# The final norm and the mixer norm of a two-block transformer as a factor on the input projection's outputs, in one block with the feed-forward stage before it

**Profiler page.** One profiled execution on the slowest core, in us unless ns is written; L12 is line 12 of the kernel. 1 busy time (PEld: TensorE's weight loads), 2 busy tenths in 40 slices (PEclk: granted clock), 3 DMA queues, 4 the chain that ended last, 5 costly groups with the idle time before them and its releaser, 6 DMA issues. The chain is left out here.

```text
span 2750.0 us, 35301 instructions
## 1 busy us (share of the span) xinstructions
PE 2462.6 (90%) x14376; PEld 1762.8 (64%) x14376; DVE 1189.1 (43%) x1741; ACT 856.7 (31%) x1305; POOL 29.7 (1%) x57
## 2 busy tenths in 40 slices
PE   5988798999999979899899997988797889999986
PEld 2872387888888866577688885755686653333322
DVE  2598235552355231574563653554424242222223
ACT  3210235331233141483542433454434231100001
POOL 0000000000000001100000000000000000000000
PEclk7998798999999999899899998999899989999998
DMA  5138311121122125001232232110131439999996
GB/s 223 54 95 281 157 47 46 62 82 56 54 65 80 55 102 236 26 1 62 75 105 88 93 114 72 58 45 24 54 123 46 161 130 412 412 408 411 412 415 243
DMA packets 93557, 390.88 MB, mean 142 GB/s; under 512 B 9072, under 2 KB 33904, under 8 KB 65264
## 3 DMA queue, kind: packets, MB, share of 16 engines
q1 hardware_dynamic: 93424, 388.97, 38.1%
HBM read 380.22 MB, written 2.10 MB: 139 GB/s over the span
## 5 line engine op out<-in xcount | busy, mean ns | idle before, releaser
L259 DVE TENSOR_TENSOR WLO<-RAW,WHI 128x1024 fp32r<-128x1024 f32 (+3 forms) x226 | 279.2, 1236 | 769.8 <-ACT WHI L248 769.8
L277 PE MATMUL PS<-XNH,WHI 128*128 128x512 f32 (+1 forms) x1856 | 579.2, 357 | 35.4 <-DVE WLO L259 15.9
L277 PE MATMUL PS<-XNH,WLO 128*128 128x512 f32 (+1 forms) x1856 | 575.4, 355 | 0.0
L277 PE MATMUL PS<-XNL,WHI 128*128 128x512 f32 (+1 forms) x1856 | 574.9, 354 | 0.0
L248 ACT ACTIVATE WHI<-RAW 128x1024 fp32r<-128x1024 f32 (+3 forms) x226 | 241.5, 1068 | 947.6 <-PE PS L277 921.4
L277 PEld LDWEIGHTS PS<-XNH,WHI 128*128 128x128 f32 x1856 | 315.7, 190 | 93.6 <-DVE WLO L259 26.0
L277 PEld LDWEIGHTS PS<-XNL,WHI 128*128 128x128 f32 x1856 | 315.7, 190 | 50.0 <-issue 0.9
L277 PEld LDWEIGHTS PS<-XNH,WLO 128*128 128x128 f32 x1856 | 315.7, 190 | 49.7
L2346 PE MATMUL PS<-RAWM,XS 128*64 128x512 f32 x912 | 216.3, 602 | 19.3 <-DMA RAWM<-experts 18.4
L277 PE MATMUL PS<-HH,WHI 128*128 128x512 f32 (+1 forms) x528 | 158.5, 354 | 0.1
L277 PE MATMUL PS<-HL,WHI 128*128 128x512 f32 (+1 forms) x528 | 158.3, 353 | 0.0
(11 more groups left out here) (303 smaller groups left out, 2730.4 us busy)
## 6 DMA issues: line engine op xcount, KB each, us to landing
RAWM<-experts SPq DMA_DIRECT2D x171, 1024.0 KB, 15.9
ADAW<-ada SPq DMA_DIRECT2D x48, 1024.0 KB, 8.0
RAW<-up SPq DMA_DIRECT2D x88, 512.0 KB, 3.3
RAW<-down SPq DMA_DIRECT2D x32, 704.0 KB, 4.1
X<-experts SPq DMA_DIRECT2D x21, 1024.0 KB, 18.3
RAW<-pw SPq DMA_DIRECT2D x24, 512.0 KB, 3.4
V<-V SPq DMA_DIRECT2D x64, 101.0 KB, 2.7
RAW<-qkv SPq DMA_DIRECT2D x12, 512.0 KB, 3.4
```

The source lines that it names most:

```text
L259: dve.tensor_tensor(prog.WLO[:, at % SPLITS, 0:to.length], prog.RAW[:, at % RAWS, 0:to.length], f32(prog.WHI[:, at % SPLITS, 0:to.length]) ...
L277: last = pe.matmul(prog.PS[:, to, a:b], w, x[:, k, a:b], start=(k == 0 and n == 0), stop=(k == g.k - 1 and n == 2))
```

**Starting point.**

| | us |
|---|---|
| time before, median of 3 runs | 2765.64 |
| lowest and highest of the 3 | 2764.26, 2772.83 |
| profiled execution, its own time | 2751.97 |
| span of the profiled execution | 2750.0 |
| TensorE (PE) matmul busy | 2462.6 (90%) |
| VectorE (DVE) busy | 1189.1 (43%) |
| ScalarE (ACT) busy | 856.7 (31%) |
| granted TensorE clock, mean | 0.943 |

**Task.**

```python
# end of the first block
    h_lat = h_lat + g2 * conv_ffn(b_lat, ffn_w_up[i], ffn_w_dw[i], ffn_b_dw[i], ffn_w_down[i])
...
    return rmsnorm(h_lat, final_g)

# start of the second block
def rms_norm(x, g):
    xf = x.astype(jnp.float32)
    y = xf * lax.rsqrt(jnp.mean(xf * xf, axis=-1, keepdims=True) + RMS_EPS)
    return (y * g.astype(jnp.float32)).astype(x.dtype)
...
        h = rms_norm(x, g_mix[l])
        u = h @ w_in[l]
        u_f, u_q, u_kv, u_kr = jnp.split(u, IN_SPLITS, axis=-1)
        y_f = fourier_mix(u_f, w_fourier[l])
        y_a = mla_attention(u_q, u_kv, u_kr, cos, sin, g_q_lat[l], w_q_up[l], g_kv_lat[l], w_kv_up[l])
        x = x + jnp.concatenate([y_f, y_a], axis=-1) @ w_out[l]
```

**Change tried.** The final norm r1 = rsqrt(mean(x^2) + eps), and the mixer norm of its result, are one number per token, so they can stand behind the linear projection. Beside the lower units of the second group, chunk by chunk, ScalarE makes XNH as X times the product of both gains (GAINS) and squares X and X times the first gain; VectorE makes XNL and adds the squares up (SUMX). `w_in` multiplies these parts. TensorE sums SUMX over the partitions after unit 0, both roots are found on 128 x 128 elements, and after unit 2 they are spread; VectorE then evicts each unit of w_in with the product of both factors (RSTD), which ScalarE did before without a factor, and rescales X by the first norm two chunks at a time. The memory tokens are loaded at the start of the feed-forward stage. The first two units of w_in are no longer interleaved chunk by chunk. The block of `rescale` and the boundary between the feed-forward stage and `mixing_input` are gone; `mixing_input` now returns a set of functions that `conv_ffn` calls. What is not shown is the same code in another place.

```diff
-def conv_ffn(prog, ups, downs, layer, segments, gate, before):
+def conv_ffn(prog, ups, downs, layer, segments, gate, before, follow=None):
...
-        HH, HL = reg.take("HH", [P, HID, TOK], F32R), reg.take("HL", [P, HID, TOK], F32R)
+        HH, HL = reg.take("HH", [P, HID, tok], F32R), reg.take("HL", [P, HID, tok], F32R)
...
+        after = follow and follow(psum_free, 2 * per)
...
+            if after is not None:
+                after.prepare_sync(sp)
             for grp in range(2):
                 run_units(sp, ups[grp].n, lambda i, s: load_ahead(prog, sp, ups[grp], i, s))
                 run_units(sp, downs[grp].n, lambda i, s: load_ahead(prog, sp, downs[grp], i, s))
+            if after is not None:
+                after.on_sync(sp)
+        if after is not None:
+            @block.gpsimd
+            def _(pool):
+                after.on_gpsimd(pool)
...
+            def down(grp, i, s):
+                split_hi_ahead(prog, act, downs[grp], i, s)
+                if grp == 1 and after is not None:
+                    after.chunk_on_scalar(act, 4 * i + s)
             norm.on_scalar(act)
             prog.use_table_of(act, ACT.Silu)
             for grp in range(2):
                 run_units(act, ups[grp].n, lambda i, s: up(grp, i, s))
-                run_units(act, downs[grp].n, lambda i, s: split_hi_ahead(prog, act, downs[grp], i, s))
+                run_units(act, downs[grp].n, lambda i, s: down(grp, i, s))
+            if after is not None:
+                after.on_scalar(act)
...
+                if grp == 1 and after is not None:
+                    after.chunk_on_vector(dve, u)
             dve.nop().then_inc(psum_free, 4)
+            if after is not None:
+                after.prepare_vector(dve)
             for grp in range(2):
                 dve.nop().then_inc(hid_lo[grp], 2)
             norm.on_vector(dve)
             for grp in range(2):
                 run_units(dve, ups[grp].n, lambda i, s: up(grp, i, s))
                 run_units(dve, downs[grp].n, lambda i, s: down(grp, i, s))
+            if after is not None:
+                after.on_vector(dve)
...
+            if after is not None:
+                after.on_tensor(pe)
...
-            if out is None:
-                sp.dma_start(prog.X[:, :, LAT:TOK], prog.dram["memT"]).then_inc(loaded, 16)
-                sp.wait_ge(loaded, 16)
-                return
...
+def mixing_input(prog, w_in, q_up, kv_up, psum_free, base):
...
+    def kept(v):
+        return 4 + base + v + 1
...
+    X, XNH, XNL = prog.X, prog.XNH, prog.XNL
+    final, mix = prog.prm3("final_1", 1), prog.prm3("g_mix", 2)
+    def prepare_sync(sp):
+        sp.dma_start(X[:, :, LAT:TOK], prog.dram["memT"]).then_inc(mem_landed, 16)
+    def prepare_vector(dve):
+        dve.tensor_tensor(prog.GAINS[:], final, mix[:, :, 0:1], ALU.mult).then_inc(gains, 1)
+    def chunk_on_scalar(act, k):
+        if k == 0:
+            act.wait_ge(gains, 1)
+        act.wait_ge(psum_free, kept(k - KD))
+        act.activation(XNH[:, k, 0:LAT], X[:, k, 0:LAT], ACT.Copy, scale=prog.GAINS[:, k, :]).then_inc(x_hi, 1)
+        if k >= 2:
+            act.wait_ge(x_summed, max(k - 2, 1))
+        act.activation(SQX[:, k % 2, 0, :], X[:, k, 0:LAT], ACT.Square)
+        act.activation(SQX[:, k % 2, 1, :], X[:, k, 0:LAT], ACT.Square, scale=final[:, k, :]).then_inc(x_squared, 1)
+    def chunk_on_vector(dve, k):
+        if k >= 1:
+            low_and_sums(dve, k - 1)
+    def low_and_sums(dve, k):
+        dve.wait_ge(x_hi, k + 1)
+        dve.scalar_tensor_tensor(XNL[:, k, 0:LAT], X[:, k, 0:LAT], prog.GAINS[:, k, :], f32(XNH[:, k, 0:LAT]),
+                                 ALU.mult, ALU.subtract).then_inc(x_lo, 1)
+        if k >= 1:
+            dve.wait_ge(x_squared, k + 1)
+            if k >= 2:
+                dve.wait_ge(x_summed, k - 1)
+            dve.tensor_tensor(SUMX[:], SQX[:, 0, :, :] if k == 1 else SUMX[:], SQX[:, k % 2, :, :], ALU.add).then_inc(x_summed, 1)
+    def on_sync(sp):
+        sp.wait_ge(prog.unit_done, w_in.base)
...
+            pe.wait_ge(rescaled, KD)
...
+            pe.wait_ge(rstd_kept, 1)
...
+        def sum_squares():
+            pe.wait_ge(x_summed, KD - 1)
+            for n in range(2):
+                last = sum_blocks(prog, pe, sums[:, n, :], lambda a, b: SUMX[:, n, a:b], LATENT, True, True)
+            last.then_inc(stats, 1)
+        def spread_roots():
+            pe.wait_ge(both_ready, 1)
+            for n in range(2):
+                last = spread_blocks(prog, pe, upper(n), ROOTS[:, n, :], LATENT)
+            last.then_inc(wide, 1)
+        for u in range(w_in.n):
+            multiply(prog, pe, w_in, u // 4, u % 4, XNH, XNL, LATENT, psum_free, base,
+                     (lambda k: pe.wait_ge(x_lo, k + 1)) if u == 0 else None)
+            if u == 0:
+                sum_squares()
+            if u == 2:
+                spread_roots()
+            if u == 3:
+                mix_matrix()
+            if u == 6:
+                sum_latents()
+            if u == 7:
+                spread_latents()
+            if u == 8:
+                rotate(0)
...
+            if v == 0:
+                act.wait_ge(stats, 1)
+                act.activation(ROOTS[:, 0, :], sums[:, 0, :], ACT.Sqrt, bias=prog.EPSC[:, 0:1]).then_inc(first_root, 1)
+                act.wait_ge(second, 1)
+                act.activation(ROOTS[:, 1, :], ROOTS[:, 1, :], ACT.Sqrt, bias=prog.EPSC[:, 0:1]).then_inc(second_root, 1)
+            if v == 2:
+                act.wait_ge(wide, 1)
+                act.activation(RSTD[:], upper(1), ACT.Copy).then_inc(rstd_kept, 1)
+            if v in (3, 4, 5):
+                for k in range(2 * v - 6, min(2 * v - 4, 5)):
+                    act.wait_ge(psum_free, kept(k))
+                    act.activation(SQ[:, k, :], U[:, k, :], ACT.Square).then_inc(squared, 1)
+            if v >= first_q:
                 act.wait_ge(prog.unit_done, g.base + u + 1)
-                if v < 5:
-                    act.activation(SQ[:, v, :], PS[:, v % 4, 0:LAT], ACT.Square).then_inc(squared, 1)
+                act.wait_ge(psum_free, kept(v - 1))
                 to, by = dest(v)
                 if v == first_q + 2:
                     act.wait_ge(tables_done, 2)
                 act.activation(to, PS[:, v % 4, 0:LAT], ACT.Copy, scale=by).then_inc(psum_free, 1)
...
+        def invert_roots():
+            dve.wait_ge(first_root, 1)
+            mean = Steps(dve, narrow)
+            mean.did(dve.reciprocal(ROOTS[:, 0, :], ROOTS[:, 0, :]))
+            mean.wait()
+            mean.did(dve.tensor_tensor(ROOTS[:, 1, :], sums[:, 1, :], ROOTS[:, 0, :], ALU.mult))
+            mean.wait()
+            dve.tensor_tensor(ROOTS[:, 1, :], ROOTS[:, 1, :], ROOTS[:, 0, :], ALU.mult).then_inc(second, 1)
+            dve.wait_ge(second_root, 1)
+            mean.did(dve.reciprocal(ROOTS[:, 1, :], ROOTS[:, 1, :]))
+            mean.wait()
+            dve.tensor_tensor(ROOTS[:, 1, :], ROOTS[:, 1, :], ROOTS[:, 0, :], ALU.mult).then_inc(both_ready, 1)
+        def keep_input(v):
+            to, by = dest(v)
+            dve.wait_ge(prog.unit_done, w_in.base + v + 1)
+            dve.scalar_tensor_tensor(to, PS[:, v % 4, 0:LAT], by, RSTD[:], ALU.mult, ALU.mult).then_inc(psum_free, 1)
+        def rescale_chunk(k):
+            dve.scalar_tensor_tensor(X[:, k, 0:LAT], X[:, k, 0:LAT], final[:, k, :], upper(0), ALU.mult, ALU.mult).then_inc(rescaled, 1)
+        low_and_sums(dve, KD - 1)
+        for v, (g, u) in enumerate(units_of):
+            split_lo_ahead(prog, dve, g, u // 4, u % 4)
+            if v == 0:
+                invert_roots()
+            if v == 2:
+                dve.wait_ge(rstd_kept, 1)
+                for w in range(3):
+                    keep_input(w)
+            if 3 <= v < first_q:
+                keep_input(v)
+            if 2 <= v < 6:
+                for k in (2 * v - 4, 2 * v - 3):
+                    rescale_chunk(k)
+            if v == 1:
+                first_angles()
+            if v == 2:
+                reduced_angles()
...
     add("ffn1", lambda: conv_ffn(prog, [gemms["up10"], gemms["up11"]], [gemms["down10"], gemms["down11"]], 1, LATENT, mod(1, 5),
-                                 normed(prog.GAIN[1][1], shift(1, 3), LATENT)))
-    add("final_1", lambda: rescale(prog, prog.prm("final_1", 0, 8)))
-    add("mix_in", lambda: mixing_input(prog, gemms["w_in"], gemms["q_up"], gemms["kv_up"],
-                                        normed(prog.prm3("g_mix", 2), None, LATENT)))
+                                 normed(prog.GAIN[1][1], shift(1, 3), LATENT),
+                                 lambda *at: mixing_input(prog, gemms["w_in"], gemms["q_up"], gemms["kv_up"], *at)))
```

More of the change, by code:

```diff
@@ L52 @@
 RAWS, SPLITS = 4, 2
-STAGE_SEMS = 40
+STAGE_SEMS = 64
 EARLY_CHUNKS = 3
@@ L137, in __init__ @@
         self.SC = self.keep("SC", [P, KD, 32], F32)
+        self.GAINS = self.keep("GAINS", [P, KD, 1], F32)
```

(294 more changed lines are left out.)

270 lines of the change are left out of this document (2 added, 268 removed).

**Predicted.** It took TensorE as the limit after the idle stretch (36.00 us busy in 36; VectorE 19.47). Terms: 31.6 + 3.9 - 1.0 - 2.0 - 1.5 - 1.0 = 30.0 us saved, so 2736 us, range 2727 to 2746.

**After the run.** Run time went down by 1.3%.

| | us |
|---|---|
| before, median | 2764.95 (2758.80 to 2772.83) |
| after, median | 2727.48 (2722.19 to 2737.59) |
| ratio after / before | 0.9867, 95% interval 0.9826 to 0.9909 |
| profiled execution after, its own time and span | 2722.89 and 2721.0 |
| span before, span after | 2750.0, 2721.0 |

The change made the kernel faster by 1.3%, 36.8 us by the ratio, with an interval of some 25 to 48 us. The two profiled executions lie 29.0 us apart.

A forecast was written before the change was run, and what follows sets the result against it.

The forecast's parts named there:

- the forecast saving: Between the last down unit and the input projection: 31.6 us idle plus 3.9 us slow units, less added work, 30.0 us.
- The second term: First two w_in units: clock of 0.63 and a 1.79 us wait take 14.9 us instead of 11.0; 3.9 us go.
- four charges: Added on TensorE's path at the seam and in the projection: 1.0, 2.0, 1.5 and 1.0 us, set against the saving.
- column sums of the squares: On TensorE's path in the projection: one added set of column sums costs about 1.0 us.
- the waits at the seam: Between down units and w_in: VectorE still has two low parts and two sums to make, about 1.5 us.
- The spread of the roots: On TensorE's path in the projection: one added spread costs about 2.0 us, by the mix matrix's row.
- late weight splits or evictions: Projection: VectorE's 13.5 us of added evictions and rescales nearly fit over some 55 us; 1 us charged.
- The way to slower: All ten w_in units at clock 0.63 or less: 48 us more, about 2783 us; chance of slower 0.02.

**Why the prediction was right.**

It forecast 2736 us with a range of 2727 to 2746; the median was 2727.48, 0.5 us inside the low edge, and 2734.98 when the same kernel was measured again beside more runs of the kernel before. That the first median fell inside the range was partly luck, as its four runs spread by 15 us. The mechanism does not rest on it: the forecast saving was 30.0 us, and the stretch that the change touches, from VectorE's last addition of a lower (down) unit to the first scaling of the latents in `mixing_input`, became 31.4 us shorter in both profiles of the changed kernel.

**The main cause.** Before, TensorE had no matrix work from the end of the last lower unit to the first unit of the input projection (w_in), while two norms ran one after the other through ScalarE, TensorE's small sums, VectorE and back; the change takes both norms out of this place. From the start of the last lower matmul to the start of the first w_in matmul it was 32.0 us (1685.87 to 1717.88) and is 0.23 us now (1691.78 to 1692.01). The stretches behind and just ahead moved by a few us in either direction, which the changed code alone does not explain (last section). Two experiments show that the chain is the cause. With only the final norm taken out of the old kernel, 15.3 of these 32 us went and the stretch fell by 13.0 us. With the new algebra, but all operand parts (the high and low part of X that the matmuls read) made after the last lower unit, the stretch was 63.0 us, between 82.7 before and 51.4 after, and the kernel took 2745.07 us against 2734.98 for the changed kernel and 2764.88 before. So making the parts beside the lower units is worth 11.6 us, and moving the norms behind the product 19.7, with the merged blocks and the new order of the first two units counted in.

**The slow first units.** The second term was that the two first w_in units, at a low clock and with a wait of 1.79 us behind them, took 14.9 us where 11.0 would do, so 3.9 us go. The 14.9 is right, but the prediction gave the two units a granted clock of 0.63, and that is the mean of a window (1705 to 1728 us) that starts in the second norm: only their first ten matmuls of 48 came at half clock, until 1722.1 us, and this cost about 2 us. The other 2 us are the wait. By the kernel's code it comes from the interleaving: units 0 and 1 end together, and a slot's next weights are split once its unit is done, so the high part of unit 2's weights is split only from 1730.43 us and the low part from 1731.52, and unit 2 starts at 1732.80. Both kernels with interleaved units (before, and before without its final norm) have this wait, and the four profiles without have none; no run changes the interleaving alone. The two units take 13.0 us now (1692.01 to 1705.05), and that includes the new sums and waits. That a stop of TensorE brings the lower clock was tested: when TensorE had to wait 5.68 us for all parts in the changed kernel, the granted clock was 0.50 afterwards and 13 matmuls came at 0.43 us spacing (the first at 0.56) instead of 0.23; with its own stops of 0.80 and 0.16 us the changed kernel shows 1.00 throughout. A clock of 0.50 is the 1.2 GHz level, 1.00 the 2.4 GHz one. The Trainium skill, "TensorE: Matmul & The Clock Gate", section "What's actually happening", says that an array that has been idle runs at half rate until it has been busy again; the traces agree, with 0.427 us a matmul after the idle stretch and 0.227 later.

**What was charged for the additions.** All four charges were a little high. The column sums of the squares took 0.57 us of TensorE's time, not 1.0, and the waits at the seam between the lower units and w_in 0.96 us (0.80 and 0.16), not 1.5; by start times, with what stands around them, the two are 2.0 us (13.0 less 11.0), not 2.5. The spread of the roots took 1.7 us, not 2.0. And the 1.0 us for late weight splits or evictions was nothing: no wait of TensorE is shown from 1699 to 1757 us, though VectorE was busy for 74% of the projection. Counted at TensorE: 31.8 us without matrix work and 1.9 us in the first two units less, 1.7 us more afterwards, together 32.0 us from the last lower matmul to the first matmul on the scaled latents (96.6 us before, 64.6 after, by start times). That the forecast has 30.0 is mostly because of the charges. The work added beside the lower units cost nothing: their stretch is 231.5 us in both profiles.

**The way to slower.** The forecast's counter-case was a clock of half speed through all ten units of w_in, which would have cost 48 us. It needed the seam's short waits to let the clock fall and to keep it low; they did not. Even the stop of 5.68 us brought half clock for 13 of 240 matmuls and 2.5 us.

**Why the first comparison showed 37 us and not 30.** The interval of that comparison, 25 to 48 us, holds both. The part of the program ahead of the second feed-forward stage, where the two kernels have the same work, took 1311.3 us in one profile of the changed kernel and 1322.9 in the next, and that is the whole difference between their spans (2721.0 and 2732.6). Two of the first four runs of the changed kernel lay at 2722 to 2723 us, none of the next four lay under 2734. Most of these 11.6 us are pace: from about 485 to 970 us, at a granted clock of 1.00, 400 matmuls take 69.3 us in the first profile and 70.7 in the second, which makes 9.4 us. What sets the pace is open. The profile of before that the prediction used had 1308.1 us there, with the quick pace: its own time was 2751.97 us against a median of 2765.

**What to carry to other kernels.**

A norm ahead of a projection is one number per token, so the projection can take unnormed operands, made chunk by chunk while the stage before still runs, and the number can enter where the outputs leave PSUM, the memory that TensorE writes to; here that took a 32 us stop of TensorE down to under 1 us. Look in TensorE's timeline for the first matmul after each norm: the time from the last matmul to it is the price, and the first matmuls behind it at half clock come on top. Do the algebra first and the overlap second (19.7 and 11.6 us here), and count what VectorE takes over against its share in that stage, not in the whole span.

**What the runs showed that was not expected.**

The clock could fall behind a short wait. In the old kernel without its final norm, a wait of 1.79 us for a weight split was followed by eight slow matmuls (seven at 0.43 us spacing), some 10 us after the clock had come back (1721.96 to 1731.88); in the old kernel itself the same wait of 1.79 us was not. What tells the two apart was not found.

TensorE can run the same matmuls at two paces at the same granted clock. In the first feed-forward stage, where no kernel is changed, 60 us hold 348 matmuls in the first profile of the changed kernel and 349 in that of the kernel before, but 341 or 342 in the four others; the changed kernel's first and second profile:

```profile
700.00:760.00 60.00, 60.00 (x348) 52.95 (x347) 25.48 (x35) 14.99 (x16) 0.00 (x0) 1.00 0.18 62
```

```profile
700.00:760.00 60.00, 60.00 (x341) 52.09 (x340) 22.07 (x30) 13.04 (x14) 0.00 (x0) 1.00 0.16 55
```

Other stretches of equal code differ by some us with the granted clock. The first group of upper units of the second feed-forward stage, with the norm ahead of them, took 151.7 us in both profiles of the changed kernel at a granted clock of 0.92, and 149.0, 149.0, 148.9 and 148.6 in the four others at 0.94, of which two have the same code up to there. The stretch with the attention took 147.4 us before and 143.9 and 143.8 after; windows of 30 us in it, some 48 us from its start, before and after:

```profile
1820.00:1850.00 30.00, 24.10 (x144) 14.72 (x146) 13.52 (x41) 11.58 (x27) 0.00 (x0) 0.83 0.00 1
```

```profile
1794.00:1824.00 30.00, 24.23 (x168) 15.80 (x168) 15.48 (x48) 13.65 (x32) 0.00 (x0) 0.89 0.00 1
```

The granted clock is 0.83 against 0.89 there. Over the whole stretch it is 0.96 in the three short cases (143.9, 143.8 and, with TensorE waiting for all parts, 143.6 us), and 0.94, 0.94 and 0.95 in the long ones (147.4 us before, 146.7 with the parts made late, 146.1 before without the final norm). The kernel with the late parts has the changed kernel's attention stage, so the change's code is not the reason by itself. Why the clock was granted differently was not found.
